# An expansion weight split moved ahead of a read-out, and the last query rotation moved behind head 0's roots and sums

**Profiler page.** How to read it: one execution, slowest core, us unless ns; L and a number is a source line. 1 busy time by engine, 2 the same in 40 slices (tenths; PEclk the granted TensorE clock), 3 DMA queues, 4 the chain that set the end, 5 groups by cost and what they waited for, 6 DMA issues and landing times. The chain is left out here.

```text
span 2310.6 us, 33345 instructions
## 1 busy us (share of the span) xinstructions
PE 2231.6 (97%) x11777; PEld 1902.3 (82%) x11777; DVE 1137.9 (49%) x2619; ACT 914.9 (40%) x1953; POOL 221.8 (10%) x234
## 2 busy tenths in 40 slices
PE   8999999999999999998998999999899999998998
PEld 6888888888888888877887878888789998986887
DVE  5544445444444444452242434344477777774232
ACT  5444444444444433442232334333355555543111
POOL 0100000000000000000000002133311111100000
PEclk9999999999999999999998999999999999998999
DMA  4333333333233333324323222333321111104331
GB/s 171 101 105 100 102 106 97 106 98 103 93 97 106 106 101 106 97 74 149 127 88 101 85 90 94 130 121 130 111 69 45 54 45 52 53 28 141 124 123 68
DMA packets 106111, 225.22 MB, mean 97 GB/s; under 512 B 10384, under 2 KB 45456, under 8 KB 105920
## 3 DMA queue, kind: packets, MB, share of 16 engines
q1 hardware_dynamic: 106048, 224.35, 30.6%
HBM read 191.42 MB, written 32.89 MB: 97 GB/s over the span
## 5 line engine op out<-in xcount | busy, mean ns | idle before, releaser
L213 PE MATMUL bank<-b_whi,x_hi 128*128 128x512 f32 x1024 | 405.0, 396 | 10.6 <-DVE b_wlo L196 10.6
L213 PE MATMUL bank<-b_whi,x_lo 128*128 128x512 f32 x1024 | 400.6, 391 | 0.0
L213 PE MATMUL bank<-b_wlo,x_hi 128*128 128x512 f32 x1024 | 400.4, 391 | 0.0
L196 DVE SCALAR_TENSOR_TENSOR b_wlo<-b_raw,g_fox,b_whi 128x512 fp32r<-128x512 f32 x256 | 181.1, 748 | 145.2 <-ACT b_whi L183 144.6
L183 ACT ACTIVATE b_whi<-b_raw,g_fox 128x512 fp32r<-128x512 f32 x256 | 170.6, 715 | 163.3 <-PE bank L213 143.0
L213 PEld LDWEIGHTS bank<-b_whi,x_hi 128*128 128x128 f32 x1024 | 192.9, 188 | 47.5 <-DVE b_wlo L196 10.8
L213 PEld LDWEIGHTS bank<-b_whi,x_lo 128*128 128x128 f32 x1024 | 192.6, 188 | 41.5
L213 PEld LDWEIGHTS bank<-b_wlo,x_hi 128*128 128x128 f32 x1024 | 192.8, 188 | 36.0
L213 PE MATMUL bank<-m_whi,x_hi 128*128 128x512 f32 x320 | 125.8, 393 | 1.2 <-DVE m_wlo L196 1.2
L213 PE MATMUL bank<-m_whi,x_lo 128*128 128x512 f32 x320 | 125.3, 391 | 0.0
L213 PE MATMUL bank<-m_wlo,x_hi 128*128 128x512 f32 x320 | 125.1, 391 | 0.0
(11 more groups left out here) (467 smaller groups left out, 5085.7 us busy)
## 6 DMA issues: line engine op xcount, KB each, us to landing
b_raw<-w_fox SPq DMA_DIRECT2D x128, 512.0 KB, 3.5
m_raw<-w_mla SPq DMA_DIRECT2D x40, 512.0 KB, 3.5
c_raw<-w_out SPq DMA_DIRECT2D x32, 512.0 KB, 3.5
g_raw<-w_out SPq DMA_DIRECT2D x32, 512.0 KB, 3.5
f_raw<-w_ukv SPq DMA_DIRECT2D x16, 512.0 KB, 3.4
queries<-e_q SPq DMA_DIRECT2D x16, 480.0 KB, 3.7
f_q<-queries SPq DMA_DIRECT2D x16, 480.0 KB, 3.4
e_raw<-w_uq SPq DMA_DIRECT2D x16, 384.0 KB, 3.3
```

Source lines behind the costliest of these rows:

```text
L196: op = eng.scalar_tensor_tensor(lo[:, k, :], raw[:, k, :], self.gain[:, K:K + 1], hi32[:, k, :], ALU.mult, ALU.subtract)
L213: op = eng.matmul(out, a, w[:, k, :], start=(first and k == 0 and i == 0), stop=(last and k == self.kk - 1 and i == len(pairs) - 1))
```

**Old kernel.**

- time, median of 3 runs: 2313.6 us (2312.1 to 2313.73)
- the profiled execution: 2312.39 us, span 2310.6 us
- mean granted TensorE clock: 0.986
- TensorE matmul busy: 2231.6 us (97%)
- VectorE, ScalarE, GpSimd busy: 1137.9, 914.9, 221.8 us
- 1655.5 to 1681.0 us: TensorE busy, granted clock: 20.25 of 25.5 us, 0.80
- 1681.0 to 1707.0 us (a head, steady): the same: 25.37 of 26.0 us, 1.00

**Reference program.**

```python
q = jnp.einsum('btc,chd->bthd', _rms_norm(q_lat, g_qa), w_uq)
qn = _rms_norm(q[..., :QK_NOPE_DIM], g_qn)
qr = _rope(_rms_norm(q[..., QK_NOPE_DIM:], g_qr), qpos)
...
kv = jnp.einsum('bsc,chd->bshd', c, w_ukv)
kn = _rms_norm(kv[..., :QK_NOPE_DIM], g_knope)
return kn, kv[..., QK_NOPE_DIM:]
...
logits = (jnp.einsum('bqhd,bkhd->bhqk', qn, kn, preferred_element_type=jnp.float32)
          + jnp.einsum('bqhr,bkr->bhqk', qr, kr, preferred_element_type=jnp.float32)) * MLA_SCALE
p = jax.nn.softmax(jnp.where(mask, logits, NEG_INF), axis=-1)
o = o.reshape(B, T, MLA_WIDTH) * jax.nn.silu(gate)
```

**Patch.** ScalarE's and VectorE's parts of the first expansion weight's split (`Gf`, head 0) are issued in front of the read-out of the last query pair instead of behind it. In the next block GpSimd rotates the last pair after the two roots of head 0 instead of before them, and VectorE scales the last pair after head 0's first sums instead of before them.

```diff
--- before.py
+++ after.py
@@ -1678,11 +1678,11 @@
                 if g < N - 2:
                     rotate_queries(pool, g)
 
-            def finish(pool):
+            def begin(pool):
                 rotate_queries(pool, N - 2)
                 root(pool, N - 1)
-                rotate_queries(pool, N - 1)
-            tail.pool = finish
+            tail.pool_begin = begin
+            tail.pool_end = lambda pool: rotate_queries(pool, N - 1)
 
         @block.scalar
         def _(act_):
@@ -1765,10 +1765,8 @@
                         Gm.used.wait(act_, 4, U)
                         act_.activation(S.pc[0][:], pc[:], ACT.Copy).then_inc(past_hi.sem, 1)
                 nxt, m = seq[j + 1] if j + 1 < len(seq) else (Gf, 0)
-                if nxt is not Gf:
-                    nxt.make_hi(act_, m, 0)
+                nxt.make_hi(act_, m, 0)
                 take(G, n)
-            Gf.make_hi(act_, 0, 0)
 
             tail.act = lambda act_: act_squares(act_, N - 1)
 
@@ -1852,17 +1850,13 @@
                         dve.wait_ge(past_hi.sem, 2)
                         dve.tensor_tensor(S.pc[1][:], pc[:], S.pc[0][:].bitcast(F32), ALU.subtract).then_inc(past_lo.sem, 1)
                 nxt, m = seq[j + 1] if j + 1 < len(seq) else (Gf, 0)
-                if nxt is not Gf:
-                    nxt.make_lo(dve, m, 0)
+                nxt.make_lo(dve, m, 0)
                 take(G, n)
                 if G is Ge and n % 2:
                     dve_scale(dve, n - 1)
-            Gf.make_lo(dve, 0, 0)
-
-            def finish(dve):
-                dve_sum_up(dve, N - 1)
-                dve_scale(dve, N - 1)
-            tail.dve = finish
+
+            tail.dve_sums = lambda dve: dve_sum_up(dve, N - 1)
+            tail.dve_scale = lambda dve: dve_scale(dve, N - 1)
 
         @block.tensor
         def _(pe):
@@ -2309,13 +2303,15 @@
             for x in (H.ptn[:], H.v[:, 2 * NT, :, :], H.pt[NT - 1][0][:], H.pt[NT - 1][1][:]):
                 pool.memset(x.bitcast(F32), 0.0).then_inc(H.zero.sem, 1)
             pool.wait_ge(H.zero.sem, 7)
-            tail.pool(pool)
+            tail.pool_begin(pool)
 
             def body(h, last):
 
                 for half, t in enumerate(H.HALF):
                     H.var.wait(pool, h, half + 1)
                     pool.tensor_tensor(H.rstd[:, t], H.ss[:, t], H.half[:, t], ALU.pow).then_inc(H.rst.sem, 1)
+                if isinstance(h, int) and h == 0:
+                    tail.pool_end(pool)
             steps(pool, HEADS, body)
 
         @block.scalar
@@ -2373,6 +2369,8 @@
                     if h is not None:
                         if name == "s0":
                             H.dve_sums(dve, h, 0)
+                            if g is None:
+                                tail.dve_scale(dve)
                         if name == "sb":
                             H.dve_keys(dve, h, 0)
                         if name == "T7":
@@ -2386,7 +2384,7 @@
                         H.dve_keys(dve, g, 1)
                         for b in (2, 3, 4):
                             H.dve_values(dve, g, b)
-            tail.dve(dve)
+            tail.dve_sums(dve)
             dve.wait_ge(H.zero.sem, 7)
             body(0, False, None)
             with dve.Fori(1, HEADS - 1) as h:
```

**Forecast.** TensorE, busy 97% of the span, was taken to bound the kernel, with gains only in its pauses. 6.2 us for head 1's earlier first tile and 0.6 us for the half clock summed to 6.8 us: 2306.8 us, range 2304.8 to 2309.8.

**After the run.** New time over old: 0.9976, so close to no change.

The changed kernel takes 2308.31 us (median of 8 runs, 2304.0 to 2309.78) against 2313.66 us for the kernel before (8 runs, 2312.1 to 2315.79). The ratio is 0.9976, 95% interval 0.9967 to 0.9985: 5.35 us faster in the medians, against 6.8 us forecast. The profiled execution took 2308.75 us, with a span of 2307.0 us.

The account below looks back on a forecast made before the run.

Parts of the forecast that it names:

- main term: Before head 0's key transposes: TensorE's 5.21 us pause goes, as keys come near 1668.3, needed at about 1669.0.
- The shorter pause that takes its place: At head 1's first tile: a wait for its weight split and head 0's values; tile at about 1671.5, against 1677.80.
- The half clock behind the old pause: On head 1's first tiles: the half clock, until about 1679.2 before, cost another 0.6 us, which is won.
- The split at the border of the stages: End of projection stage: VectorE's 1.21 us weight split moves into idle time before the read-out; stage ends 1.2 us earlier.
- the slow side: Late rotation drags beside busy VectorE, head 0's gates come over 10 us later than reckoned, near 2319 us; slower 0.03.
- the first term: Up to head 1's first tile: it comes at about 1671.5 against 1677.80, all shifts included, priced at 6.2 us.

**Why the prediction was right in its main term and missed two smaller ones.**

**The main cause.** The kernel is 5.35 us faster (2308.31 against 2313.66 us) because a pause of 5.2 us on TensorE, before head 0's key transposes, is gone. GpSimd rotated the last pair of query heads, left over from the projection stage, and only then took the root that head 0's keys need; with the rotation behind the roots, the keys are ready before TensorE asks for them. The pause itself gave way to a shorter one of 1.36 us, and TensorE's clock no longer fell there. With only the rotation and the scaling moved the kernel took 2307.08 us, ratio 0.9974 (0.9965 to 0.9984), which the runs can't tell from the whole change (0.9976, 0.9967 to 0.9985). With only the weight split moved it took 2312.66 us, ratio 0.9999 (0.9990 to 1.0008). And with VectorE's scaling put back in its old place but the rotation still moved, the pause stayed away; head 0's tiles took 1.07 us longer in that run, at half clock, so at most about that much of the pause can belong to the scaling.

**The shorter pause that takes its place: right.** I had said that the wait for the keys would give way to a shorter one, in which head 1's first tile waits for its weight split and head 0's values, and that this tile would come at 1671.5 us. That is 17.15 us after head 0's first tile, which I had moved to 1654.35 us (1655.54 less 1.2). Measured were 17.17 us, with a wait of 1.36 us, against 22.26 us before. That makes 5.1 us. That it fits to 0.02 us is in part luck. With the rotation moved, it was 17.1 to 17.2 us in three traces, and 18.25 us in two, where the half clock at head 0's start lasted longer.

**The half clock behind the old pause: right.** I had counted 0.6 us for what the lower clock behind the old pause cost head 1's first tiles. From the first of them to the first attention product of head 0 TensorE needed 3.66 us before, with a granted clock of 0.50 at first, and 2.98 us after, at 1.00, which is 0.7 us less. The transposes in front of these tiles gained as well: from the first key transpose to head 1's first tile it was 2.44 us before, at 0.50 and without a gap, and 2.77 us after, of which 1.36 us were the wait. So the work took 1.41 us, and about 1.0 of the 5.1 us above is clock too.

**The split at the border of the stages: the step that failed.** I had taken its whole 1.2 us off the path, from the idle time of ScalarE and VectorE, and had checked only whether the engine that does it was free. Measured were 0.4 us: TensorE's pause at the border of the stages went from 4.70 to 4.32 us. The split starts 0.16 us before GpSimd's root for the last but one pair of query heads, and that root lasts 4.45 us beside it instead of 3.54; VectorE's scaling, which waits for the root, ends the stage. With the split's second operand taken from PSUM instead of SBUF, VectorE was as busy beside the root, the root was back at 3.54 us, and the pause shrank from 4.32 to 3.56 us. The Trainium skill, "SBUF — State Buffer", in the section "SBUF: two separate sides", has it that GpSimd shares one pair of ports with VectorE as an exclusive lock, which whoever starts first keeps for its whole instruction, where VectorE's has two SBUF inputs and GpSimd's reads SBUF. The trace agrees: 0.91 us more for the root, near the 1.06 us that the split still had to run when the root started.

**What the new neighbours cost: not in my sum.** The rotation runs now beside VectorE's work on head 0. The key operation of the 64 new rows lasts 0.85 us instead of 0.34, the value operation of the new rows 0.66 instead of 0.27; both read SBUF alone. VectorE is late by 0.9 us with the row maximum of the last query tile, and TensorE waits 0.49 us for the softmax behind it. With the last rotation left out both operations were short again (0.33 and 0.27 us), and the stretch from head 1's first tile to the next weight split fell from 23.55 to 22.80 us. It was 23.49 us before, so this loss cancels the 0.7 us that the clock gave back in the same stretch. I had named a rotation dragging beside a busy VectorE, as the slow side; it was VectorE that dragged, and the rotation kept its 3.37 us for the products.

**The sum.** Forecast were 6.2 us (the split's 1.2 and the pause's 5.1) and 0.6 us, together 6.8. By its own times, 1677.80 less 1671.5, the first term is 6.3. Measured in the traces: 0.4 + 5.1 + 0.7 - 0.7, which with the unrounded stretches is 5.4 us, and 5.35 us in the medians. Both misses come from work of VectorE and GpSimd that was put side by side: 0.8 us at the border and 0.7 us in head 1.

**The slow side did not come.** I had feared that the late rotation would hold up the load of head 0's gates, which is issued behind it. The gates were issued at 1683.01 us, 2 us later than I had reckoned, and VectorE used them at 1689.80 without a wait.

**What to carry to other kernels.**

Before work is moved into an engine's idle time, look at what its neighbour does at that moment: an operation of VectorE with two SBUF operands (1.22 us) made GpSimd's beside it 0.91 us longer, operations of GpSimd (0.84 us each) made VectorE's 0.39 and 0.51 us longer, and a chain that ends a stage can pass through both. Where one engine serves two chains, put first what TensorE will ask for first, even if that leaves the older chain open; here it removed 5 us for a delay of 6 us in a load that nobody waited for. And add a forecast up against the chain that takes over once the old wait is gone, not against the whole of the old wait: here the pause of 5.2 us gave way to another of 1.4 us.

**What the runs showed of the hardware.**

The delay that cost the forecast its first term could have been read in the trace of the kernel before. There too a weight split of VectorE runs beside a root of GpSimd, in every head but the last, which has no weight left to split:

```profile
1676.20 1.22 DVE L192 TENSOR_TENSOR f_wlo<-f_raw,f_whi 128x1024 fp32r<-128x1024 f32 x1
1676.37 2.07 POOL L2318 TENSOR_TENSOR f_rstd<-f_ss,f_half 128x5 f32<-128x5 f32 x1 [2.22 <-DVE f_ss L2246]
...
2064.98 1.17 POOL L2318 TENSOR_TENSOR f_rstd<-f_ss,f_half 128x5 f32<-128x5 f32 x1 [10.07 <-DVE f_ss L2246]
```

The same root takes 1.17 us in the last head, and 2.07 us beside the split (2.10 to 2.22 us in the heads between). That is 0.9 us more, as at the border, and the split still had 1.05 us to run.

An operation of VectorE with one SBUF input can be held back too. In the kernel before, the small `e_ss` scaling of 128x10 took 0.18 us while GpSimd was idle, and 0.82 us at 1659.66 us, beside the rotation's products:

```profile
1647.79 0.18 DVE L1586 TENSOR_SCALAR e_ss<-e_ss 128x10 f32<-128x10 f32 x1
...
1657.08 3.36 POOL L1568 TENSOR_TENSOR e_rt<-e_raw,e_tab 128x320 f32<-128x320 f32 x4
1657.41 1.49 DVE L1583 TENSOR_REDUCE e_ss<-e_sq 128x10 f32<-128x1280 f32 x1 [2.19 <-ACT e_sq L1578]
...
1659.66 0.82 DVE L1586 TENSOR_SCALAR e_ss<-e_ss 128x10 f32<-128x10 f32 x1
```

Not every such operation is: VectorE's reduction of 128x1280 took 1.49 us at 1657.41 us, beside the rotation's products, and 1.48 us at 1645.55 us with GpSimd idle. The four products last 3.36 us together, about 0.84 us each, and what VectorE lost (0.64 us here, and 0.51 and 0.39 us in the changed kernel for the two operations on the new rows) is each time less than one of them. The Trainium skill, "SBUF — State Buffer", in the section "SBUF: two separate sides", names VectorE's two-port performance mode as the other case that takes the lock; whether the scaling ran in it, no run here shows. Operations of VectorE with an operand in PSUM did not suffer: the four key operations of 128x128 took 1.13 us together beside the rotation in the changed kernel, and 1.13 us with GpSimd idle in the kernel before.

The half clock after the border pause does not always last as long. In the traces of this study head 0's tiles took 13.9 to 14.0 us in five kernels and 15.0 us in two, one with a border pause of 4.7 us and one with 4.3. The kernel before is among the five, with a pause of 4.7 us, so the pause's length does not decide it. Worked out from the windows' granted clock, it had fallen 1.1 to 1.2 us before the first tile in the two, while TensorE waited. In the five it fell less than half a microsecond before that tile, or behind it. In the kernel before, whose first tile starts at 1655.54, it was still 1.00 here:

```profile
1654.00:1655.00 1.00, 0.00 (x0) 0.00 (x0) 1.00 (x2) 0.00 (x0) 0.00 (x0) 1.00 0.00 0
```

What made it fall earlier in the two, the runs do not show. In the kernel before such a loss would vanish in the wait for the keys; once that wait is gone, it shows in the time.
